# Paged attention of a decoder step: all four key pair turns of the next group ahead of the present group's maximum

**Profile.** One profiled execution on the slowest core, in us unless ns is written; L12 is line 12 of the kernel. 1 busy time (PEld: TensorE's weight loads), 2 busy tenths in 40 slices (PEclk: granted clock), 3 DMA queues, 4 the chain that ended last, 5 costly groups with the idle time before them and its releaser, 6 DMA issues.

```text
span 2180.3 us, 34267 instructions
## 1 busy us (share of the span) xinstructions
PE 1963.0 (90%) x14862; PEld 1669.6 (77%) x14862; DVE 1338.9 (61%) x1538; ACT 473.3 (22%) x817; POOL 533.8 (24%) x416
## 2 busy tenths in 40 slices
PE   6987877688989979999698978999999999999987
PEld 5965665388756654444698856999999999999987
DVE  6775756435666668887444264688368458285563
ACT  4111001013244425455212042200000000000013
POOL 2312121112200013443232501322332332332321
PEclk8988888698989989999799998999999999999998
DMA  4102021101100048887111331111111110211102
GB/s 136 49 10 60 2 58 30 26 24 29 29 21 1 1 174 303 326 331 265 46 40 58 126 112 39 54 49 38 50 49 42 47 59 29 59 44 44 54 27 88
DMA packets 157267, 165.10 MB, mean 76 GB/s; under 512 B 18486, under 2 KB 143436, under 8 KB 152988
## 3 DMA queue, kind: packets, MB, share of 16 engines
q1 hardware_dynamic: 142538, 82.70, 13.1%
q0 software_dynamic: 7168, 75.50, 9.1%
q10 hardware_dynamic: 7412, 4.71, 0.7%
HBM read 153.95 MB, written 9.03 MB: 75 GB/s over the span
## 4 chain that ended last, share of the span: by engine, by line
PE 72%; DVE 20%; ACT 4%; issue 2%; DMA 1%; ACTq 0%; DVEq 0%; POOL 0%; SPq 0%
PE PS L699 16%; PE PS L700 15%; PE PS L701 15%; PE PS L716 4%; PE PS L934 4%; DVE cu L1944 3%; PE PS L887 3%; PE PS L964 3%; PE PS L867 2%; DVE Sst L1586 2%; DVE ct L1930 1%; PE PS L924 1%; PE PS L949 1%; PE PS L757 1%; DVE atail L1934 1%
## 5 line engine op out<-in xcount | busy, mean ns | idle before, releaser
L627 POOL CAST whi<-wraw 128x1024 fp32r<-128x1024 f32 (+4 forms) x146 | 128.3, 879 | 1220.5 <-PE PS L701 1097.7
L699 PE MATMUL PS<-BH,whi 128*128 128x344 f32 x1152 | 370.0, 321 | 3.5 <-ACT RB L1146 3.5
L700 PE MATMUL PS<-BL,whi 128*128 128x344 f32 x1152 | 369.1, 320 | 0.0
L701 PE MATMUL PS<-BH,wlo 128*128 128x344 f32 x1152 | 368.9, 320 | 0.0
L629 POOL TENSOR_TENSOR wlo<-wraw,whi 128x1024 fp32r<-128x1024 f32 (+4 forms) x146 | 293.5, 2010 | 11.7
L699 PEld LDWEIGHTS PS<-BH,whi 128*128 128x128 f32 x1152 | 217.8, 189 | 4.0 <-ACT RB L1146 4.0
L700 PEld LDWEIGHTS PS<-BL,whi 128*128 128x128 f32 x1152 | 217.6, 189 | 0.0
L701 PEld LDWEIGHTS PS<-BH,wlo 128*128 128x128 f32 x1152 | 217.6, 189 | 0.0
L699 PE MATMUL PS<-XH,whi 128*128 128x344 f32 x528 | 178.2, 338 | 28.6 <-DVE Sst L1586 17.9
L1852 DVE TENSOR_TENSOR XT<-PS,XT 128x1032 f32<-128x1032 f32 x56 | 69.0, 1232 | 204.0 <-PE PS L701 203.9
L700 PE MATMUL PS<-XL,whi 128*128 128x344 f32 x528 | 175.2, 332 | 0.0
(11 more groups left out here) (386 smaller groups left out, 3714.6 us busy)
## 6 DMA issues: line engine op xcount, KB each, us to landing
wraw<-in_w_up_dram SPq DMA_DIRECT2D x44, 512.0 KB, 3.8
wraw<-in_w_in_dram SPq DMA_DIRECT2D x21, 512.0 KB, 4.2
wraw<-in_w_down_dram SPq DMA_DIRECT2D x24, 256.0 KB, 2.9
wraw<-in_w_down_dram SPq DMA_DIRECT2D x16, 320.0 KB, 3.2
xstage<-in_x_prompt_dram SPq DMA_DIRECT2D x8, 512.0 KB, 6.3
wraw<-in_w_out_dram SPq DMA_DIRECT2D x8, 512.0 KB, 3.7
sV<-in_cache_mem_v_dram SPq DMA_DIRECT2D x8, 512.0 KB, 4.9
sK<-in_cache_mem_k_dram SPq DMA_DIRECT2D x8, 512.0 KB, 3.9
```

Source lines behind the costliest of these rows:

```text
L627: gp.tensor_copy(hi, raw).then_inc(w_hi_done, 1)
L699: pe.matmul(out, wh[:, t, 0:m], hi[:, tile(t), s], start=(t == first), stop=False)
L700: pe.matmul(out, wh[:, t, 0:m], lo[:, tile(t), s], start=False, stop=False)
L701: ins = pe.matmul(out, wl[:, t, 0:m], hi[:, tile(t), s], start=False, stop=(t == last))
```

**Starting point.**

| | us |
|---|---|
| median of 3 runs | 2189.92 |
| lowest, highest | 2184.78, 2190.3 |
| the profiled execution | 2182.06 |
| its span, first to last instruction | 2180.3 |
| paged attention, within the span | about 806 to 1042 |

**Computes.**

```
q_lat  = einsum('bthn,lhn->bthl', q_nope, w_uk)
s_past = einsum('bthl,bpl->bhtp', q_lat, ckv_past) + einsum('bthr,bpr->bhtp', q_rope, krope_past)
...
p   = softmax(concat([s_past, s_new]) * scale)
lat = einsum('bhtp,bpl->bthl', p[..., :P], ckv_past) + ...
```

**Change tried.** VectorE turns all four key pairs of group g + 1 ahead of the maximum of group g, where it turned three ahead of it and the fourth behind it. For g = 31, where there is no next group, nothing changes, nor for the turns of group 0 ahead of the loop.

```diff
--- before.py
+++ after.py
@@ -1794,13 +1794,11 @@
             for g in range(GT):
                 if g + 1 < GT:
                     turn_rope_keys(g + 1)
-                    for n in range(3):
+                    for n in range(4):
                         turn_key_pair(g + 1, n)
                 if g and g % NG == 0:
                     sequence_total(g // NG - 1)
                 group_max(g)
-                if g + 1 < GT:
-                    turn_key_pair(g + 1, 3)
             sequence_total(NS - 1)
             ve.wait_ge(seq_l, NS)
             sequence_values(ve, step, NS - 1)
```

**Predicted.** TensorE was taken to bound the paged attention, VectorE not far behind. Zero for ordinary groups and the sooner pair, plus 2.9 us for late pages, on the median 2189.92 gave 2192.8 us; range 2184.5 to 2199 us.

**After the run.** Run time stayed within half a per cent, up by 0.22%.

| | us |
|---|---|
| kernel before, median of 20 runs | 2186.58 (2179.6 to 2191.94) |
| changed kernel, median of 20 runs | 2190.98 (2185.29 to 2197.44) |
| ratio, with its 95% interval | 1.0022 (1.0011 to 1.0032) |
| profiled execution of the changed kernel | 2190.27, span 2188.5 |

The mean of its 44 runs is 2189.8 us. The mean of the kernel before, over its 103 runs in these three series and in two others, is 2186.9: 2.9 us less, with an interval, worked out from the spread of both, of 1.4 to 4.4. One run of the kernel before in the slow state, of 3774.28 us, is left out. Series by series the means lie 4.8, 0.2 and 2.3 us apart, and only the first interval leaves out zero: the loss is likely, its size is not well known.

A forecast was written before the change was run, and what follows sets the result against it.

The forecast's parts named there:

- An ordinary group costs nothing: Paged attention, pages in time: VectorE needs 5.81 us either way, stands ready 0.85 us early; cost zero.
- The pair turned sooner is worth nothing, and its new wait costs nothing: Pair 3 ahead of the maximum: gain zero, at most 1.6 us; its wait for pair 2's use, zero.
- A late page puts the whole 1.16 us on the maximum: Late-page groups: VectorE can't start sooner; TensorE late by d - 0.41 for page wait d, 5.8 us over 14 pages.
- The five-group sum: Losses at five maxima behind late pages in the profiled execution, after cover by TensorE's own lateness: together 2.9 us.
- What is queued around the maximum: Work on VectorE, ScalarE and POOL behind a late maximum reaches the end through TensorE's turn of the weights, counted there.
- Pages late everywhere: Rival: pages late in nearly all groups, 28 at 0.41 us, 11.5 us in all, 2201.4 us; chance 0.17.
- Pages setting the pace: Rival: transfers at their limit absorb TensorE's lateness, so no change, 2189.9 us; chance 0.18.
- A gain beyond the noise: Rival: sooner pair saves 1.6 us, no maximum late, 2188.3 us; chance 0.11, of which 0.07 beyond 0.3%.
- The stops as cover: TensorE's own stops, loads 33.6 us in 95 places, hide late maxima: cost 2.9 us with them, 5.8 without.

The follow-up runs named there:

- these three series: The changed kernel measured three times beside the kernel before: ratios 1.0022, 1.0001 and 1.0012.
- pages at rest: Kernel before and changed kernel, both fetching only the first four groups' pages and using them again: 2164.55 us with three turns ahead of the maximum, 2164.54 with four.
- three buffers: Kernel before and changed kernel, both with three page buffers in place of four, each page requested one group later: 2262.41 us with three turns, 2280.44 with four.

**Why the prediction was right, and where it wasn't.**

**The bound and the direction.** A small loss inside 0.3% was forecast, 2192.8 us on the median then known, and 2.9 us over the kernel before. Measured are 2190.98, inside the range, and 4.4 by the first series' medians, 2.9 (1.4 to 4.4) by the means of all. The kernel before had come down to 2186.58 with more runs; the difference is what to compare.

**An ordinary group costs nothing.** Right as far as seen: 6.66 us and 0.84 us of waiting in the rows, and equal medians with pages at rest.

**The pair turned sooner is worth nothing, and its new wait costs nothing.** Right, by the same pair of runs. The wait for key pairs went from 5.5 to 4.7 us in 8 places, and not down to the first group's four waits as forecast.

**A late page puts the whole 1.16 us on the maximum.** Right in kind: page waits rose to 21 and 29.3 us, 19 maxima had no wait of their own where 6 had none before, with three buffers the order cost 18.0 us. The term was sized wrong. The prediction's 2.9 us came from five groups of the old execution; the new ones show three, four and one wait of TensorE beyond the last group's, of which 1.1 us on average is from late pages. Landing times and stops fall differently each time, and a late maximum often meets a TensorE that is late anyway. The five-group sum took one throw of these dice for the rule. It also counted a late TensorE by its wait alone, where the two longest waits were followed by some 3 us at half the clock, 1.5 us each time.

**What is queued around the maximum.** This step failed. The prediction named POOL's work on the sequence only as something behind a late maximum, and never set it against VectorE's sum of the sequence, L1788, which the change also moves later by a turn. Before, that product ran ahead of POOL's L606 by 1.7 to 3.0 us in all seven places. The closest was this:

```profile
899.34 0.12 DVE L1788 TENSOR_TENSOR dsm<-dsm 128x4 f32<-128x4 f32 x1
```

```profile
901.08 1.90 POOL L606 TENSOR_TENSOR Og<-Og,dsm 128x1024 f32<-128x1024 f32 x1
```

In the three profiles of the change it ran ahead by 0.65 to 2.14 us in eighteen of 21 places. In the other three it was held until POOL's product ended, with the maximum behind it: once it began 0.07 us into that product, and twice 0.29 and 0.25 us ahead of its recorded start, while POOL was still on the page request before it. The leads of the kernel before were to be had before the prediction, and a turn's 1.16 us takes the closest down to 0.58. That the total still came out at 2.9 us is partly luck: an oversized term, and two missing ones, the collisions and the clock. That collisions cost the changed kernel time is read from these rows and not shown by a run: a kernel with four turns and the sum moved out of the way was not run.

The Trainium skill, "SBUF — State Buffer", section "SBUF: two separate sides", says that VectorE operations with two SBUF inputs and GpSimd operations take one shared pair of ports as an exclusive lock: whichever starts first has it for its whole length, and the other fully blocks. The rows agree in the main: 0.12 us alone, 2.23, 2.19, 1.86 and 1.73 us beside POOL's product, ending with it each time, while four turns with one input keep their 4.58 us beside it (at 844.70 in the second profile of the change). In who has it they agree only in part: in three places of these runs VectorE's record starts first, by 0.25 to 0.43 us behind a page request of POOL, and VectorE is held all the same, while with pages at rest and no request a lead of 0.19 us was enough. What makes the difference stays open.

**The rivals.** Pages late everywhere didn't come about by itself (21, 21 and 24 waits for pages in the three profiles), but with three buffers its mechanism did. Pages setting the pace so that the change costs nothing is out: later pages made it dearer. The prediction took this rival to hold by the limit of about 358 GB/s that it cites from the Trainium skill ("DMA: Bandwidth & Descriptors", section "Bandwidth"), but the stage's 305 GB/s lie under that figure too. A gain beyond the noise was seen in no series.

**The stops as cover.** The prediction had them right as a fact and gave no cause; without page traffic they are gone, and with three buffers too. Whether fetching of instructions makes them no run here shows, so these rows don't speak against the rule on it that the prediction cites from the Trainium skill ("Runtime: NRT & Kernel Launch", section "Instruction fetch mechanics").

**What to carry to other kernels.**

Where one in-order engine serves two consumers, price a swap by the worst arrival of its inputs, not the usual one: a turn ahead of a reduction was free at 6.66 us a group and cost 0.6 us a group once the inputs were late. List every instruction that a swap delays, small ones too, and set each beside what GpSimd does at that moment; here a small product with two SBUF inputs was held for nearly the whole of GpSimd's. Count behind a long stop of TensorE the lower clock as well: 1.5 us here behind each of two stops of 2.25 and 2.88 us. And when a loss hangs on chance meetings, one profile doesn't size it: three gave waits of 4.9 us down to 0.3.

**What the runs showed of the hardware that was not expected.**

A 128x4 product on VectorE took 1.65 to 2.37 us when it met a 1.90 us product on GpSimd, 14 to 20 times its 0.12. Stops of up to 2.6 us at TensorE's loads of L934, with no releaser in the profile, were gone with the page transfers, and with three buffers; without the transfers the ordinary group went from 6.66 to 6.49 us and the kernel became 22.7 us faster. Behind waits of TensorE of 2.25 and 2.88 us its granted clock stood at 0.50 for over 3 us of full work. Swapping two requests of POOL, 1.25 us apart, so that the larger went second, cost 3.4 us by the medians, and the waits for pages rose from 11.5 to 18.7 us.
